# Two expert stages of one Trainium2 kernel: outputs stored as rows and summed per token, overflow in blocks of 128 rows

## The chip, the cores and the metric

One Trainium2 chip, one core. The time is the device time of one execution in microseconds (us). TensorE is called PE here, VectorE DVE, ScalarE ACT, GpSimd POOL and SyncE SP.

## What is computed

The kernel computes two blocks in float32 on 256 latent tokens (and, in the second block, 256 context tokens) of width 1024. The change lies in the two expert stages of the second block:

```python
def moe(h, router_w, router_b, w_gate, w_up, w_down):     # 16 experts, 2 per token, hidden 512
    t = h.reshape(-1, D_MODEL)
    scores = jax.nn.sigmoid(t @ router_w)
    ...                                                   # best group of 4, best 2 in it
    wts = wts / jnp.sum(wts, axis=-1, keepdims=True)
    combine = jnp.sum(jax.nn.one_hot(expert_idx, N_EXPERTS) * wts[..., None], axis=1)
    def expert(acc, p):
        wg, wu, wd, gate_col = p
        y = (jax.nn.silu(t @ wg) * (t @ wu)) @ wd
        return acc + gate_col[:, None] * y, None
    out, _ = lax.scan(expert, jnp.zeros(t.shape), (w_gate, w_up, w_down, combine.T))
    return out
```

Stage 1 takes 512 tokens (context and latent together), stage 2 the 256 latent tokens. With the inputs given, the reference's router sends to the 16 experts, in stage 1, 29, 61, 41, 37, 47, 32, 44, 51, 161, 158, 207, 50, 42, 25, 18 and 21 tokens, and in stage 2 at most 48 to any expert but two, which get 74 and 84.

## The kernel before

An expert's weights are six units of 1 MB: four for gate and up (512 of the 1024 rows each), two for down. An **item** is one expert with up to `CAP` = 64 tokens. Each expert has one **home** item; tokens past 64 go to **overflow** items of 64 rows that follow in a loop (`Fori`), the expert read from a table. A matrix product in float32 is two records in the profile, a transpose one.

`route` scores and picks, and gives each token two rows of a table in DRAM, `token_rows`; `places_of` holds their numbers. POOL then writes each token's vector to its two rows by indirect transfers (L2530). The first two items pick their tokens by a product (`gather`, L2561), the others load 64 rows (`load_rows`, L2505, ACT's queue, two transfers of 128 KB to partitions 0 to 63 and 64 to 127).

PE's order in an item (`item` in `experts`): four units of gate and up (L2587), and after each a quarter of the **scatter** of the item before (L2598: the item's output, 64 rows, times a matrix `spread` that holds for each token its weight in its column). Then it transposes `weigh` into `spread` (L2579), the hidden values (L2604) and the next item's rows (L2573), and multiplies the two down units (L2613). The 64-row operands fill half of the array's columns; two products of such a pair run side by side.

ACT: silu (L2660), copies of what was transposed (L2664, L2652, L2667), copy of the output (L2669). DVE: `weigh` from the router's weights (L2692), the hidden product (L2736), and for each scattered quarter the add to the residual `x2` with the modulation as a factor (`add`, L3135 and L3136 in stage 1, L3165 in stage 2).

SP loads the weights. The six slots of `feed` and the ten of `ahead` are a ring of 16 units: unit u is loaded when unit u-16 is used. A stage begins with 16 units loaded. Overflow items use only the six slots: a unit of the next item is loaded when the same unit of this one is used. At the end SP loads the first six units of the next stage (L191).

Early in the kernel POOL fills `token_rows` with zeros, 512 KB at a time (L1415), next to the feed-forward products of the first block (L1433).

Of the kernel before, what the change touches and what calls it, by code (L numbers as in the profile page):

```python
# [26 lines left out]
P = 128  # L27
D = 1024
# [12 lines left out]
CHOICES = 2  # L41
CAP = 64
ITEMS = 32
MOST_ROWS = (ITEMS + 2) * CAP
AHEAD = 10
BY_PRODUCTS = 2
GRID_W = 64
# [203 lines left out]
class Kit:  # L251


    def __init__(self, nc, hold):
        self.nc = nc
        self.const = hold(nc.sbuf_tensor("const", [P, KEPT_WORDS], F32))
        self.const_first = None
        self.vec = hold(nc.sbuf_tensor("vec", [P, VTILES * P], F32))
        self.bank = [hold(nc.psum_tensor(f"bank{b}", [P, 512], F32)) for b in range(8)]
        self.feed = Feed(nc, hold)  # L260
        self.tensors = 0
        self.small = {}
        self.small_loaded = hold(nc.semaphore("small_loaded"))
        self.rest_loaded = hold(nc.semaphore("rest_loaded"))
        self.token_rows = nc.dram_tensor("token_rows", (MOST_ROWS, D), F32, kind="Internal").ap()
        self.rows_zeroed = hold(nc.semaphore("token_rows_zeroed"))
        self.ahead_loaded = [hold(nc.semaphore(f"ahead_loaded{a}")) for a in range(AHEAD)]
        self.ahead_loads = [0] * AHEAD
# [2039 lines left out]
                    add(n)  # L2308


def route(kit, inp, hn, T, share, tokens, places_of):

# [6 lines left out]
    with ExitStack() as mem:  # L2319
# [5 lines left out]
        chosen = new("chosen", NT, 16)  # L2325
        full, above = new("full_items", 7), new("full_items_over", 16, 7)
        home, over, delta = new("home_row", NT, 16), new("over_row", NT, 16), new("over_shift", 16)
        first_of, part, low = new("first_row_of_expert", 16), new("row_parts", NT, 2, 16), new("lower_row", NT)
        weights, places, start, upto = share
        flat = lambda ap: ap.rearrange("p a b -> p (a b)")  # L2330
        ps = kit.bank[0][:, 0:NT * 16].rearrange("p (t n) -> p t n", t=NT)

# [60 lines left out]
        with stage(nc, "counted", "v") as (block, counted, vsem):  # L2393
            before = kit.bank[0][:, 0:NT * 16].rearrange("p (t n) -> p t n", t=NT)
            total = kit.bank[1][:, 0:16]
            fulls = -(-T // CAP) - 1

            @block.tensor
            def _(pe):
                for t in range(NT):  # L2400
                    last = pe.matmul(total, kit.c("ones"), chosen[:, t, :], start=t == 0, stop=t == NT - 1)
                for t in range(NT):
                    for s in range(t + 1):
                        last = pe.matmul(before[:, t, :], kit.c("ones") if s < t else kit.c("tri_f"), chosen[:, s, :], start=s == 0, stop=s == t)
                last.then_inc(counted, 1)

            @block.vector
            def _(dve):
                v = Signal(vsem)
                number = kit.c("count")[:, 0:16]  # L2410
                by_token = lambda ap: ap.unsqueeze(1).broadcast_to([P, NT, 16])
                v.by(dve.tensor_scalar(full[:, 0:fulls], kit.c("count")[:, 1:1 + fulls], float(CAP), 0.5, ALU.mult, ALU.add))
# [12 lines left out]
                v.link(dve, dve.scalar_tensor_tensor(delta[:, :], start[:, :], float(CAP), delta[:, :], ALU.mult, ALU.add))  # L2425
                v.link(dve, dve.scalar_tensor_tensor(over[:, :, :], places[:, :, :], CAP - 0.5, by_token(delta[:, :]), ALU.is_gt, ALU.mult))
                v.link(dve, dve.tensor_tensor(home[:, :, :], home[:, :, :], over[:, :, :], ALU.add))
                v.by(dve.tensor_tensor(part[:, :, 0, :], home[:, :, :], chosen[:, :, :], ALU.mult))
                v.link(dve, dve.scalar_tensor_tensor(part[:, :, 1, :], home[:, :, :], float(MOST_ROWS), chosen[:, :, :], ALU.subtract, ALU.mult))
                v.by(dve.tensor_reduce(den[:, :], part[:, :, 0, :], AX.X, ALU.max))  # L2430
                v.link(dve, dve.tensor_reduce(low[:, :], part[:, :, 1, :], AX.X, ALU.min))
                v.by(dve.tensor_copy(places_of[:, 0, :], den[:, :]))
                v.by(dve.tensor_scalar(places_of[:, 1, :], low[:, :], float(MOST_ROWS), None, ALU.add))


# [21 lines left out]
def experts(kit, T, table, share, tokens, add, inp, layer, places_of, ahead, spare):  # L2457
# [11 lines left out]
    weights, places, start, upto = share  # L2469


    most = EXPERTS + max(1, (CHOICES * T - 1) // CAP)
# [2 lines left out]
    with ExitStack() as mem:  # L2475
# [11 lines left out]
        with stage(nc, "units_used", "rows_written", "row_loaded", "pick_ready", "weigh_ready", "gathered", "xt_copied", "x_turned", "x_copied", "silu_ready",  # L2487
# [4 lines left out]

            def last_over(engine):
                engine.wait_ge(table_ready, 1)
                return engine.value_load(table[0:1, ITEMS:ITEMS + 1], min_val=0, max_val=most - EXPERTS - 1)


            slot = [(feed.taken + j) % SLOTS for j in range(SLOTS)]
# [181 lines left out]
            def _(dve):  # L2680
# [14 lines left out]
                def add_scattered(item, m):  # L2695
                    dve.wait_ge(scattered, item * 4 + m + 1)
                    add(dve, m, kit.bank[6][:, 0:T])
                    add(dve, FOURTH + m, kit.bank[7][:, 0:T]).then_inc(added, 1)

                def overflow_table():  # L2700
# [11 lines left out]
                    v.by(dve.tensor_scalar(table[:, ITEMS:ITEMS + 1], upto[:, 15:16], 1.0, 1.0, ALU.max, ALU.subtract))  # L2712
# [34 lines left out]
                    item(i + EXPERTS, i + (EXPERTS - 1))  # L2747
                for m in range(4):
                    add_scattered(last + EXPERTS, m)


def hgrn2(kit, x2, hn, out):
# [338 lines left out]
def second_block(kit, inp, x2, out_dram):  # L3091

    nc = kit.nc
    with ExitStack() as mem:
# [33 lines left out]
        shifts(kit, mod, 4, "norm_ffn_g_2", 0, gain)  # L3128
        norm_both(3, load_first_ahead(kit, inp, 0, ahead, range(free_early, AHEAD)))
        tokens = of_layer.enter_context(kit.sb("moe_tokens", [P, T2 // P, D]))  # L3130
        places_of = of_layer.enter_context(nc.sbuf_tensor("row_of_token", [P, 2, T2 // P], I32))
        route(kit, inp, hn[:, :, :], T2, share, tokens, places_of)

        def add_both(e, c, ps):
            e.scalar_tensor_tensor(x2[:, c, CTX], ps[:, CTX], m(5, c, 0), x2[:, c, CTX], ALU.mult, ALU.add)  # L3135
            return e.scalar_tensor_tensor(x2[:, c, LAT], ps[:, LAT], m(5, c, 1), x2[:, c, LAT], ALU.mult, ALU.add)  # L3136

        experts(kit, T2, table, share, tokens, add_both, inp, 0, places_of, ahead, hn)
        of_layer.close()

        mod = mod_later
# [10 lines left out]
        def residual(e, s, c, ps):  # L3152
# [9 lines left out]
        share = (share[0][:, 0:SEQ // P], share[1][:, 0:SEQ // P], share[2], share[3])  # L3162
        route(kit, inp, hn[:, :, 0:SEQ], SEQ, share, tokens, places_of)
        experts(kit, SEQ, table, share, tokens,
                lambda e, c, ps: e.scalar_tensor_tensor(x[:, c, :], ps, m(5, c, 1), x[:, c, :], ALU.mult, ALU.add), inp, 1, places_of, ahead, hn)  # L3165
# [72 lines left out]
```

## Time and profile before

| | |
|---|---|
| median of 3 runs | 2725.28 us (2722.91 to 2725.92) |
| the profiled execution, its own time | 2726.74 us |
| its span, first to last instruction | 2724.5 us, mean granted PE clock 0.931 |
| busy share of the span | PE 89%, PE weight load 61%, DVE 41%, ACT 19%, POOL 2% |
| DMA over the span | 487.21 MB, mean 179 GB/s |
| DMA in stages 1 and 2 | 360 to 400 GB/s in most slices |
| stage 1, first gate product to last add | 1639.9 to 2040.1 us |
| stage 2, the same | 2427.5 to 2700.7 us |

The stages of the program follow one another with a barrier between them, so a stage can be read by itself. All times "at" below are microseconds from the span's start.

### The profile page before, as it was taken

Reading aid. Unit: us, or ns where it says so; the run is one execution under the profiler, and the core shown is the slowest. Engines: PE = TensorE matmul, PEld = TensorE weight load, DVE = VectorE, ACT = ScalarE, POOL = GpSimd, SP = SyncE. Lnnn points to the kernel's source line nnn. Section 1 sums busy time; section 2 is a strip of 40 time slices with the busy share of each in tenths; the row PEclk is TensorE's granted clock in tenths of the full one; section 3 lists DMA queues with packets and bytes.
Section 4 is the critical chain, followed back from the end, with each engine's and each line's share of the span. In section 5 each row is a group of like instructions: output and inputs, shape, how many; then the busy total and the mean of one; then the engine's idle time right before and its main releaser. Section 6 shows DMA issues by size and latency. Waiting matters only on the chain. (4 is left out here: it accounts for less than half of the span.)

```text
span 2724.5 us, 35582 instructions
## 1 busy us (share of the span) xinstructions
PE 2424.0 (89%) x14207; PEld 1651.2 (61%) x14207; DVE 1122.8 (41%) x2411; ACT 530.2 (19%) x1032; POOL 57.9 (2%) x62
## 2 busy tenths in 40 slices
PE   7998977797999679999777969999988999879996
PEld 6887877786888534454774444444437567755553
DVE  1465134312000249994576134544441355223232
ACT  0133411101000010013320021111112566121111
POOL 0000022001000000000000000000000000000000
PEclk9999989898999789999788979999988999879998
DMA  7442462146442412554002229997972122369995
GB/s 241 139 139 93 142 214 94 47 141 223 155 145 72 158 31 93 186 186 166 20 1 93 92 101 385 382 394 283 362 281 78 62 79 77 153 262 392 399 394 199
DMA packets 236828, 487.21 MB, mean 179 GB/s; under 512 B 12882, under 2 KB 192132, under 8 KB 205060
## 3 DMA queue, kind: packets, MB, share of 16 engines
q1 hardware_dynamic: 220896, 458.21, 46.1%
q10 hardware_dynamic: 11604, 11.68, 1.6%
q0 software_dynamic: 4176, 15.21, 1.4%
q8 instruction: 106, 1.74, 0.3%
q14 instruction: 46, 0.38, 0.0%
HBM read 468.80 MB, written 16.25 MB: 178 GB/s over the span
## 5 line engine op out<-in xcount | busy, mean ns | idle before, releaser
L1788 PE MATMUL bank<-hn,weights 128*128 128x512 f32 x640 | 280.0, 598 | 8.6 <-PEq L164 8.6
L1788 PEld LDWEIGHTS bank<-hn,weights 128*128 128x128 f32 x640 | 121.7, 191 | 159.6 <-issue 159.6
L1861 DVE SCALAR_TENSOR_TENSOR conv_sum<-mixer_then_weights_ahead,vec,conv_sum 128x572 f32<-128x572 f32 x240 | 174.9, 819 | 0.0
L482 PE MATMUL bank<-u,weights 128*128 128x256 f32 x768 | 171.3, 380 | 1.4 <-PEq L164 1.4
L2598 PE MATMUL bank<-hn,expert_out 64*128 64x512 f32 (+1 forms) x656 | 159.2, 563 | 15.0 <-DVE x_both L3136 8.2
L3015 PE MATMUL bank<-hn,weights 128*128 128x512 f32 (+1 forms) x512 | 169.2, 488 | 0.0
L3135 DVE SCALAR_TENSOR_TENSOR x_both<-bank,mod,x_both 128x256 f32<-128x256 f32 x184 | 88.2, 480 | 193.3 <-PE bank L2598 193.1
L2587 PE MATMUL bank<-weights,gathered 128*64 128x256 f32 x1344 | 161.3, 384 | 3.0 <-DMA weights<-in_moe_w_up 0.9
L482 PEld LDWEIGHTS bank<-u,weights 128*128 128x128 f32 x768 | 145.4, 191 | 25.2 <-issue 6.5
L1433 PE MATMUL bank<-u,weights 128*128 128x256 f32 x704 | 154.3, 383 | 4.9 <-PEq L164 4.9
L1433 PEld LDWEIGHTS bank<-u,weights 128*128 128x128 f32 x704 | 135.2, 192 | 23.8 <-issue 5.1
L2587 PEld LDWEIGHTS bank<-weights,gathered 128*64 128x64 f32 x1344 | 91.2, 137 | 86.3 <-issue 43.7
L3015 PEld LDWEIGHTS bank<-hn,weights 128*128 128x128 f32 x512 | 96.0, 190 | 65.3 <-issue 58.4
L3165 DVE SCALAR_TENSOR_TENSOR x_both<-bank,mod_later,x_both 128x256 f32<-128x256 f32 x144 | 63.1, 480 | 161.9 <-PE bank L2598 159.6
L2235 PE MATMUL bank<-mixer_then_weights_ahead,weights 128*128 128x512 f32 x256 | 111.3, 595 | 0.0
L2598 PEld LDWEIGHTS bank<-hn,expert_out 64*128 64x128 f32 x656 | 50.4, 188 | 83.1 <-issue 39.8
L534 PE MATMUL bank<-u,weights 128*128 128x256 f32 x384 | 85.6, 387 | 4.8 <-DVEq L542 4.8
L3136 DVE SCALAR_TENSOR_TENSOR x_both<-bank,mod,x_both 128x256 f32<-128x256 f32 x184 | 87.5, 475 | 0.0
L2235 PEld LDWEIGHTS bank<-mixer_then_weights_ahead,weights 128*128 128x128 f32 x256 | 48.6, 191 | 60.1 <-issue 60.1
L534 PEld LDWEIGHTS bank<-u,weights 128*128 128x128 f32 x384 | 74.6, 195 | 15.6 <-DVEq L542 5.0
L573 PE MATMUL bank<-ffn_hidden,weights 128*128 128x256 f32 x352 | 77.9, 385 | 2.2 <-PEq L164 2.2
L2587 PE MATMUL bank<-mixer_then_weights_ahead,gathered 128*64 128x256 f32 x640 | 77.4, 384 | 0.0
(513 smaller groups left out, 3374.1 us busy)
## 6 DMA issues: line engine op xcount, KB each, us to landing
weights<-in_mod_w SPq DMA_DIRECT2D x48, 1024.0 KB, 7.2
weights<-in_moe_w_gate SPq DMA_DIRECT2D x42, 1024.0 KB, 9.0
weights<-in_moe_w_up SPq DMA_DIRECT2D x42, 1024.0 KB, 10.0
weights<-in_moe_w_down SPq DMA_DIRECT2D x42, 1024.0 KB, 9.5
weights<-in_w_in SPq DMA_DIRECT2D x36, 1024.0 KB, 5.0
weights<-in_ab_w_in SPq DMA_DIRECT2D x20, 1024.0 KB, 5.2
mixer_then_weights_ahead<-in_moe_w_gate SPq DMA_DIRECT2D x20, 1024.0 KB, 8.9
mixer_then_weights_ahead<-in_moe_w_up SPq DMA_DIRECT2D x20, 1024.0 KB, 9.9
```

Source lines behind the costliest of these rows:

```text
L482: last = pe.matmul(bank(n), unit[:, k, m * P:(m + 1) * P], x(k), start=k == 0, stop=k == ktiles - 1)
L534: last = pe.matmul(kit.bank[n % 4][:, 0:T], unit[:, k, m * P:(m + 1) * P], x(k), start=k == 0, stop=k == DC - 1)
L573: last = pe.matmul(kit.bank[m][:, 0:T], unit[:, k, m * P:(m + 1) * P], x(at + k), start=at + k == 0, stop=at + k == total - 1)
L1433: last = pe.matmul(kit.bank[which + n % 2][:, 0:T], unit[:, k, m * P:(m + 1) * P], x(k), start=k == 0, stop=k == DC - 1)
L1788: last = pe.matmul(tile_bank(n)[:, :], unit[:, k, lane * P:(lane + 1) * P], hn[:, k, :], start=k == 0, stop=k == DC - 1)
L1861: ins = dve.scalar_tensor_tensor(s, x, w, s, ALU.mult, ALU.add)
L2235: last = pe.matmul(kit.bank[n % 4][:, 0:T2], unit[:, k, (n % 2) * P:(n % 2 + 1) * P], x(k), start=k == 0, stop=k == DC - 1)
L2587: last = pe.matmul(bank[lane(ab), 0:256], xg[:, k, j // 2, :], unit[:, k, ab * 256:(ab + 1) * 256], start=j < 2 and k == 0, stop=j >= 2 an ...
L2598: last = pe.matmul(kit.bank[6 + ab][:, 0:T], y[lane(ab), m * P:(m + 1) * P], spread[lane(ab), :], start=True, stop=True)
L3015: last = pe.matmul(bank, units[key][:, k, lane * P:(lane + 1) * P], hn[:, k, cols], start=k == 0, stop=k == DC - 1)
L3135: e.scalar_tensor_tensor(x2[:, c, CTX], ps[:, CTX], m(5, c, 0), x2[:, c, CTX], ALU.mult, ALU.add)
L3136: return e.scalar_tensor_tensor(x2[:, c, LAT], ps[:, LAT], m(5, c, 1), x2[:, c, LAT], ALU.mult, ALU.add)
```

## The change

Both stages call a new function, `experts_by_rows`; `experts` is no longer called.

- There is no scatter, no `weigh`, no `spread`, and no add inside an item. An item's output (64 x 1024) is copied from its bank by DVE and stored back into the item's own rows of `token_rows` by ACT's queue, as two transfers of 128 KB.
- Overflow items have 128 rows (`OVER`): one load of 512 KB, products with all 128 columns of the array, one store of 512 KB.
- When all is stored, POOL brings each token's two rows back by indirect transfers into `ahead` (8 in stage 1, 4 in stage 2, 512 KB each). ACT multiplies the first by its weight, DVE multiplies the second and adds, PE transposes the sum, DVE adds it to the residual. The weights per row (`pair`) come from `weight_pairs`, six DVE operations after item 4.
- The transposed hidden values are copied by DVE instead of ACT.
- `token_rows` has 3200 rows instead of 2176, so the zero fill has 25 transfers instead of 17.
- The loop runs at least 2 overflow items (before: at least 1). A stage holds 37 semaphores instead of 27.

```diff
-MOST_ROWS = (ITEMS + 2) * CAP
+OVER = 2 * CAP
+MOST_ROWS = EXPERTS * CAP + (ITEMS - EXPERTS + 1) * OVER
 ...
-            fulls = -(-T // CAP) - 1
+            fulls = -(-(T - CAP) // over_rows)
 ...
-                v.link(dve, dve.scalar_tensor_tensor(delta[:, :], start[:, :], float(CAP), delta[:, :], ALU.mult, ALU.add))
+                v.link(dve, dve.scalar_tensor_tensor(delta[:, :], start[:, :], float(over_rows), delta[:, :], ALU.mult, ALU.add))
 ...
+def experts_by_rows(kit, T, table, share, tokens, add, inp, layer, places_of, ahead, spare):
...
+            @block.gpsimd
+            def _(pool):
...
+                pool.wait_ge(all_stored, 1)
+                for t in range(NT):
+                    for which_row in range(2):
+                        pool.indirect_dma_start(back[:, t, which_row, :], None, rows[:, :],
+                                                bass.IndirectOffsetOnAxis(ap=places_of[:, which_row, t:t + 1], axis=0)).then_inc(kit.row_back[2 * t + which_row], 16)
...
+                def gate_up_over(i, j):
+                    unit = over_arrived(pe, i, j).rearrange("p (k n) -> p k n", k=4)
+                    for k in range(4):
+                        last = pe.matmul((gate_bank, up_bank)[j % 2][:, :], xg_over[:, 4 * (j // 2) + k, :], unit[:, k, :],
+                                         start=j < 2 and k == 0, stop=j >= 2 and k == 3)
+                    last.then_inc(over_used, 1)
...
+                for at in range(EXPERTS):
+                    pe.wait_ge(x_copied, at + 1)
+                    for j in range(4):
+                        gate_up(at, j)
+                    if by_products(at + 1):
+                        gather(at + 1)
+                    if at + 1 < EXPERTS:
+                        turn_gathered(at + 1)
+                    else:
+                        turn_over(16)
+                    pe.wait_ge(hidden_ready, at + 1)
+                    for b in range(2):
+                        turned = pe.transpose(h_bank[:, b * P:(b + 1) * P], hidden[:, b:256:2], kit.c("ident"))
+                    turned.then_inc(h_turned, 1)
+                    if at >= 2:
+                        pe.wait_ge(y_copied, at - 1)
+                    pe.wait_ge(h_copied, at + 1)
+                    for j in range(2):
+                        down(at, j)
...
+                with pe.Fori(0, last + 1) as i:
+                    pe.wait_ge(over_copied, i * 2 + 2)
+                    for j in range(4):
+                        gate_up_over(i, j)
+                    turn_over(i * 16 + 32)
...
+                    for j in range(2):
+                        down_over(i, j)
+                    pe.wait_ge(over_y_by_v, i + 1)
+                    pe.wait_ge(over_y_by_a, i + 1)
...
+                    act.wait_ge(y_copied, at + 1)
+                    for ab in range(2):
+                        act.dma_start(rows[at * CAP:(at + 1) * CAP, ab * HALF:(ab + 1) * HALF], y[at % 2][lane(ab), 0:HALF]).then_inc(y_stored, 16)
...
+                act.wait_ge(y_stored, last * 16 + (32 * EXPERTS + 16))
+                act.nop().then_inc(all_stored, 1)
...
+                for t in range(NT):
+                    dve.wait_ge(weighed, t + 1)
+                    dve.wait_ge(kit.row_back[2 * t + 1], 16 * kit.rows_back)
+                    dve.scalar_tensor_tensor(back[:, t, 1, :], back[:, t, 1, :], pair[:, t, 1:2], back[:, t, 0, :], ALU.mult, ALU.add).then_inc(summed, 1)
+                    if t >= 2:
+                        add_half(0, range(4 * (t - 2), 4 * (t - 1)))
+                add_half(NT // 2 - 1, range(DC))
```

Two places in the order of the instructions. The first is PE in a home item and in the overflow loop. Before (the ring's tensor prints as `ven_mixer_then_weights_ahead`, `hn` holds scratch, `xN` counts instructions):

```order
L2587 MATMUL bank<-ven_mixer_then_weights_ahead,gathered 64x256 x8
L2598 MATMUL bank<-hn,expert_out 128x512 x2
L2579 MATMUL bank<-const,hn 128x128 x4
L2604 MATMUL bank<-const,expert_hidden 128x128 x2
L2573 MATMUL bank<-const,hn 128x128 x4
L2613 MATMUL bank<-ven_mixer_then_weights_ahead,hidden_turned 64x512 x8
```

The first two of these rows come four times in an item. With the change, first a home item, then the loop's body (L2908 to L2916) and what follows it:

```order
L2886 MATMUL bank<-ven_mixer_then_weights_ahead,hn 64x256 x32
L2878 MATMUL bank<-const,hn 128x128 x4
L2934 MATMUL bank<-const,expert_hidden 128x128 x2
L2894 MATMUL bank<-ven_mixer_then_weights_ahead,hidden_turned 64x512 x8
L2908 MATMUL bank<-weights,hn 128x512 x16
L2902 MATMUL bank<-const,hn 128x128 x8
L2950 MATMUL bank<-const,expert_hidden 128x128 x4
L2916 MATMUL bank<-weights,hidden_turned 128x512 x8
L2965 MATMUL bank<-const,ven_mixer_then_weights_ahead 128x128 x32
```

The eight scatter products and four transposes are gone from an item; a loop item has half as many gate and up products, each 128 x 512, and as many down products, each 128 wide; 32 transposes stand behind the loop (stage 1).

The second is ACT's queue, in the last home item and the loop (L2975 is the load of overflow rows, L3008 and L3019 are the stores):

```order
L2999 ACTIVATE silu_gate<-bank 128x256
L2992 COPY hn<-bank 128x512 x2
L2975 DMA hn<-token_rows 128x1024
L3008 DMA token_rows<-hn 64x512 x2
```

```order
L3012 ACTIVATE silu_gate<-bank 128x512
L2992 COPY hn<-bank 128x512 x2
L2975 DMA hn<-token_rows 128x1024
L3016 COPY hn<-bank 128x512
L3019 DMA token_rows<-hn 128x1024
```

Every item now has a load and a store on that queue, where before it had the load alone.

## Rows read from the trace of the kernel before

**Rows 1.** Windows, all engines: us, busy of PE, PEld, DVE, ACT, POOL, PEclk, DMA, GB/s

```profile
1820.00:1880.00 60.00, 60.00 (x384) 27.87 (x385) 28.32 (x75) 9.44 (x19) 0.00 (x0) 1.00 1.02 392
1880.00:1900.00 20.00, 20.00 (x134) 9.48 (x132) 10.27 (x28) 2.89 (x6) 0.00 (x0) 1.00 0.37 152
2500.00:2560.00 60.00, 60.00 (x433) 31.07 (x428) 17.75 (x44) 9.61 (x21) 0.00 (x0) 1.00 1.02 394
```

**Rows 2.** Timeline of PE, stage 1: first and second overflow item

```profile
1906.38 1.90 PE L2587 MATMUL bank<-weights,gathered 128*64 128x256 f32 x16
...
1918.80 0.64 PE L2573 MATMUL bank<-const,hn 128*128 128x128 f32 x4
1919.43 3.65 PE L2613 MATMUL bank<-weights,hidden_turned 128*64 128x512 f32 x16
1922.91 1.90 PE L2587 MATMUL bank<-weights,gathered 128*64 128x256 f32 x16
```

**Rows 3.** Timeline of PE, stage 2: start of the first overflow item

```profile
2660.36 1.90 PE L2587 MATMUL bank<-weights,gathered 128*64 128x256 f32 x16
```

**Rows 4.** Timeline of SP: the last two home units, stage 1, then stage 2

```profile
1858.70 3.27 SPq L2453 DMA_DIRECT2D mixer_then_weights_ahead<-in_moe_w_down  x2
...
2623.54 2.59 SPq L2453 DMA_DIRECT2D weights_ahead<-in_moe_w_down  x2
```

**Rows 5.** DMA issues of 1860:1900 and 2624.9:2630: count, KB, us to landing

```profile
mixer_then_weights_ahead<-in_moe_w_down SPq DMA_DIRECT2D x1, 1024.0 KB, 10.5
...
weights_ahead<-in_moe_w_down SPq DMA_DIRECT2D x2, 1024.0 KB, 30.8
```

**Rows 6.** DMA queues of 1965:1972, then 1972:1976: packets, MB, share of 16 engines

```profile
q1 hardware_dynamic: 407, 2.99, 101.0%
...
q1 hardware_dynamic: 128, 0.93, 78.2%
q10 hardware_dynamic: 159, 0.26, 24.5%
```

**Rows 7.** Timeline of PE, 1639: first item of stage 1, without scatter

```profile
1639.92 7.13 PE L2587 MATMUL bank<-weights,gathered 128*64 128x256 f32 x64 [0.68 <-ACT gathered L2652]
```

**Rows 8.** Timeline of PE, 1050:1054: products with 128 columns, 512 wide

```profile
1049.57 4.88 PE L1788 MATMUL bank<-hn,weights 128*128 128x512 f32 x11
```

**Rows 9.** Timelines of the ends of stage 1 and stage 2

```profile
2022.35 0.58 ACT L2669 COPY expert_out<-bank 128x512 f32<-128x512 f32 x1 [1.74 <-PE bank L2613]
...
2039.67 0.48 DVE L3136 SCALAR_TENSOR_TENSOR x_both<-bank,mod,x_both 128x256 f32<-128x256 f32 x1
...
2691.93 0.58 ACT L2669 COPY expert_out<-bank 128x512 f32<-128x512 f32 x1 [1.96 <-PE bank L2613]
...
2699.86 0.88 DVE L3165 SCALAR_TENSOR_TENSOR x_both<-bank,mod_later,x_both 128x256 f32<-128x256 f32 x2 [1.33 <-PE bank L2598]
```

**Rows 10.** One line each: DVE and PE shapes, indirect transfers, landing of the zero fill

```profile
L2530 POOL DMA_INDIRECT token_rows<-moe_tokens,row_of_token x8: 950/952/1007, 1631.7 to 1640.6; - x8
...
DMA to landing us min/median/max: 3.1/9.9/18.2
...
L2095 DVE TENSOR_TENSOR x_dt<-mixer_then_weights_ahead,dt 128x1024 f32<-128x1024 f32 x8 | 9.4, 1221 | 3.2 <-PE bank L2071 3.2
...
L319 DVE COPY out_tokens<-bank 128x512 f32<-128x512 f32 x2 | 1.4, 692 | 3.3 <-PE bank L307 3.3
...
L307 PE MATMUL bank<-const,hn 128*128 128x128 f32 x16 | 3.6, 423 | 4.5 <-PEq L164 4.5
```

**Rows 11.** Windows as in Rows 1: PE with idle time between its products

```profile
460.00:480.00 20.00, 16.95 (x190) 16.15 (x191) 6.99 (x11) 3.77 (x7) 9.27 (x8) 1.00 0.48 165
440.00:460.00 20.00, 14.83 (x208) 14.12 (x208) 11.10 (x21) 2.66 (x5) 3.67 (x3) 0.91 0.16 49
1600.00:1620.00 20.00, 17.85 (x86) 17.88 (x87) 3.92 (x14) 4.76 (x8) 0.00 (x0) 0.51 0.00 0
```

More of the change, by code:

```diff
@@ L265, in __init__ @@
         self.token_rows = nc.dram_tensor("token_rows", (MOST_ROWS, D), F32, kind="Internal").ap()
+        self.row_back = [hold(nc.semaphore(f"row_back{b}")) for b in range(2 * (2 * SEQ // P))]
+        self.rows_back = 0
         self.rows_zeroed = hold(nc.semaphore("token_rows_zeroed"))
@@ L2308, in _, with route @@
                     add(n)
-def route(kit, inp, hn, T, share, tokens, places_of):
+def route(kit, inp, hn, T, share, tokens, places_of, over_rows):
     nc = kit.nc
@@ L2327, in route @@
         home, over, delta = new("home_row", NT, 16), new("over_row", NT, 16), new("over_shift", 16)
-        first_of, part, low = new("first_row_of_expert", 16), new("row_parts", NT, 2, 16), new("lower_row", NT)
-        weights, places, start, upto = share
+        first_of = new("first_row_of_expert", 16)
+        weights, places, start, upto, part, high, low = share
         flat = lambda ap: ap.rearrange("p a b -> p (a b)")
@@ L2411, in _ @@
                 by_token = lambda ap: ap.unsqueeze(1).broadcast_to([P, NT, 16])
-                v.by(dve.tensor_scalar(full[:, 0:fulls], kit.c("count")[:, 1:1 + fulls], float(CAP), 0.5, ALU.mult, ALU.add))
+                v.by(dve.tensor_scalar(full[:, 0:fulls], kit.c("count")[:, 0:fulls], float(over_rows), CAP + 0.5, ALU.mult, ALU.add))
                 v.by(dve.tensor_scalar(first_of[:, :], number, float(CAP), None, ALU.mult))
@@ L2429, in _ @@
                 v.link(dve, dve.scalar_tensor_tensor(part[:, :, 1, :], home[:, :, :], float(MOST_ROWS), chosen[:, :, :], ALU.subtract, ALU.mult))
-                v.by(dve.tensor_reduce(den[:, :], part[:, :, 0, :], AX.X, ALU.max))
+                v.by(dve.tensor_reduce(high[:, :], part[:, :, 0, :], AX.X, ALU.max))
                 v.link(dve, dve.tensor_reduce(low[:, :], part[:, :, 1, :], AX.X, ALU.min))
-                v.by(dve.tensor_copy(places_of[:, 0, :], den[:, :]))
+                v.by(dve.tensor_copy(places_of[:, 0, :], high[:, :]))
                 v.by(dve.tensor_scalar(places_of[:, 1, :], low[:, :], float(MOST_ROWS), None, ALU.add))
@@ L2468, in experts @@
     assert UNITS % RING == 0
-    weights, places, start, upto = share
+    weights, places, start, upto, _, _, _ = share
     most = EXPERTS + max(1, (CHOICES * T - 1) // CAP)
@@ L2494, in last_over @@
                 engine.wait_ge(table_ready, 1)
-                return engine.value_load(table[0:1, ITEMS:ITEMS + 1], min_val=0, max_val=most - EXPERTS - 1)
+                return engine.value_load(table[0:1, ITEMS:ITEMS + 1], min_val=1, max_val=most - EXPERTS - 1)
             slot = [(feed.taken + j) % SLOTS for j in range(SLOTS)]
@@ L2711, in overflow_table @@
                     v.by(dve.tensor_copy(table[:, EXPERTS:ITEMS], which[:, :]))
-                    v.by(dve.tensor_scalar(table[:, ITEMS:ITEMS + 1], upto[:, 15:16], 1.0, 1.0, ALU.max, ALU.subtract))
+                    v.by(dve.tensor_scalar(table[:, ITEMS:ITEMS + 1], upto[:, 15:16], 2.0, 1.0, ALU.max, ALU.subtract))
                     v.link(dve, dve.tensor_tensor(skipped[:, :], number, skipped[:, :], ALU.subtract))
@@ L3130, in second_block, with add_both @@
         tokens = of_layer.enter_context(kit.sb("moe_tokens", [P, T2 // P, D]))
+        row_parts = lambda NT: [of_layer.enter_context(kit.sb(name, [P, *shape])) for name, shape in (
+            ("row_parts", (NT, 2, 16)), ("higher_row", (NT,)), ("lower_row", (NT,)))]
+        share = (*share, *row_parts(T2 // P))
         places_of = of_layer.enter_context(nc.sbuf_tensor("row_of_token", [P, 2, T2 // P], I32))
[L3132 to L3138, printed above, removed]
+        route(kit, inp, hn[:, :, :], T2, share, tokens, places_of, OVER)
+        def add_both(e, who, c, ps):
+            return e.scalar_tensor_tensor(x2[:, c, (CTX, LAT)[who]], ps, m(5, c, who), x2[:, c, (CTX, LAT)[who]], ALU.mult, ALU.add)
+        experts_by_rows(kit, T2, table, share, tokens, add_both, inp, 0, places_of, ahead, hn)
         of_layer.close()
@@ L3161, in second_block @@
         places_of = of_layer.enter_context(nc.sbuf_tensor("row_of_token_later", [P, 2, SEQ // P], I32))
[L3162 to L3165, printed above, removed]
+        share = (share[0][:, 0:SEQ // P], share[1][:, 0:SEQ // P], share[2], share[3], *row_parts(SEQ // P))
+        route(kit, inp, hn[:, :, 0:SEQ], SEQ, share, tokens, places_of, OVER)
+        experts_by_rows(kit, SEQ, table, share, tokens,
+                lambda e, who, c, ps: e.scalar_tensor_tensor(x[:, c, :], ps, m(5, c, 1), x[:, c, :], ALU.mult, ALU.add), inp, 1, places_of, ahead, hn)
         of_layer.close()
```

255 lines of the change are left out of this document (added).

## The prediction

> **What bounds the kernel now.** The windows come first, because the changed stages can be bound by two things at once. In stage 1's home items PE is busy without a gap and the DMA engines are full as well; the same holds in stage 2 [rows 1]. So the question for each stage is which would wait if the other were faster. The timeline of PE gives an item of stage 1 as 16.53 us, from one gate product to the next at the same place [rows 2]. In stage 2 the 16 home items take 2427.5 to 2660.4, 14.6 us each [rows 3]. The engine that would wait is seen in SP's timeline together with the time to landing: in stage 1 the last home unit (issued as the second of a pair, at about 1861.6) lands 10.5 us later, at 1872.1, and PE needs it only at about 1904, one down unit before the 1906.4 of [rows 2]. In stage 2 the same unit is issued at about 2625.7 and lands 30.8 us later, at 2656.5, and PE starts the next item at 2660.4 [rows 3 to 5]. Stage 2 is thus at the limit of the transfers already, with nothing to spare; stage 1 is bound by PE and has some 30 us to spare at its end. The dip of 1880:1900, where the DMA is busy 37% [rows 1], is the same fact: home and first overflow units were all there.
>
> Away from row loads the SP queue moves 2.99 MB in 7 us, 0.427 MB/us [rows 6]. A unit of 1.049 MB costs 2.46 us.
>
> **Home items.** Gone from an item are eight scatter products and four transposes. Without a scatter the four gate and up units take 7.1 us [rows 7]. Four transposes are 0.6 and two 0.3; the down units, from 1919.43 to 1922.91, are 3.5 [rows 2]. The waits for the hidden product and for the copy of the hidden values, which had scatter and transposes as cover, are now bare, some 0.6 us. Together 12.1 us for an item on PE. DVE and ACT have less than that. But an item's six units alone take 14.8 us of transfers, so from the time when the 16 units loaded ahead are used up, PE waits and the transfers set the pace in both stages. What the change adds to them decides, and that is the store: 2 x 128 KB for each item, 15 pairs before the last home unit lands. No row shows a store like it. Its bytes alone are 0.26 MB, 0.6 us. The nearest row is the load of rows, with the same size, queue and partitions: in the 4 us of 1972:1976 the SP queue moves 0.93 MB, which is 2.2 us of its pace, so the pair costs 1.8 us, three times its bytes [rows 6]. I take 1.3 us, a little above the middle, because shape and queue are those of the load and only the direction differs: 15 x 1.3 = 20 us. Ends: 9 and 27 us.
>
> The Trainium skill ("DMA: Bandwidth & Descriptors", section "Anatomy of one DMA — SWDGE (gpsimd) path") has a transfer cost about 2 us of fixed time, mostly the receipt, and beyond that bytes/436e9; by that the pair takes 0.6 us from the others and the whole sum would be near 2723. The row of the loads speaks against it.
>
> Home items then end 1.8 us (one down unit on PE) after the last unit. Stage 1: 1872.1 + 20 + 1.8 = 1893.9, where it was 1906.4: **12.5 earlier**. Stage 2: 2656.5 + 20 + 1.8 = 2678.3, where it was 2660.4: **17.9 later**. There PE's saving is worth nothing.
>
> **Overflow items.** The router's counts leave three experts over 64 in stage 1: 161, 158 and 207 have 97, 94 and 143 tokens over. In blocks of 64 that is 2+2+3 = 7, in blocks of 128 it is 1+1+2 = 4. In stage 2, 10 and 20 tokens over are 2 items either way. Products with 128 columns and 512 wide come every 0.43 us a record [rows 8]. 32 records of gate and up are 13.7 us, 16 of down 6.9. Twelve transposes at 0.13 are 1.5 [rows 2]. The copy of the hidden values (128 x 512) is 0.7 us with a hand-over of 0.1, and so is the copy of the output, for which PE now waits before the next item [rows 10]. Sum 13.7 + 6.9 + 1.5 + 0.8 + 0.8 = 23.7, with the loop's branch 24.0 us, against 14.8 us of transfers: PE bound, ends 23 and 26. One us goes for the first unit's arrival. Stage 1: 1893.9 + 1 + 4 x 24 = 1990.9, where the last down product ended at 2022.3: **31.4 earlier**. Stage 2: 2678.3 + 1 + 2 x 24 = 2727.3, where it was 2691.9: **35.4 later**. A block of 10 or 20 rows costs here what a full one costs.
>
> **The end of a stage.** Before, it is the last scatter with its adds: 2022.3 to 2040.1 is 17.8 us, 2691.9 to 2700.7 is 8.8 us [rows 9]. Now: copy 0.8; store of 512 KB 3.1 (the shortest landing of the zero fill's same size); hand-over to POOL 0.3; indirect transfers, issued every 1.27 us (8.9 us from first to last of 8), 7 gaps = 8.9 in stage 1, 3 gaps = 3.8 in stage 2; the last one's landing 3.1, taken as the store's; DVE 128 x 1024 1.2; eight transposes 1.8 at the pace of the kernel's last ones; eight adds 0.4 apart, 3.2; hand-overs 0.3 [rows 9, 10]. That is 22.7 and 17.6 us. ACT's scaling of the first row hides behind the second's transfer; the first half's adds hide behind the later transfers in stage 1. The end costs **4.9 more** in stage 1 and **8.8 more** in stage 2, each give or take 3. Ten more semaphores to clear at a barrier I put at 0.7 us a stage, 1.4 in all (an estimate between 0 and 2).
>
> **At nothing:** the eight more zero transfers (4.2 MB, about 10 us) lie beside the first block's feed-forward, whose PE stretch runs on for 100 us; without that cover they would cost their 10 us. The weight pairs (DVE, under 3 us once) lie in item 4, where DVE has most of its time free.
>
> **Sum.** Stage 1: -31.4 + 4.9 = -26.5. Stage 2: +35.4 + 8.8 = +44.2. With 1.4 for the barriers the change is +19.1 us, from a profiled 2726.74 to 2745.8; on the median, 1.5 lower, 2744. What stage 1 gains, stage 2 gives back and more, because its two overflow items are nearly empty, its end is longer, and its home items were never PE's to shorten.
>
> **The rivals.**
> *Stores are cheap (the other side).* Each us less for a pair takes 15 us off each stage, 30 us in all. At 0.66 us a pair the change is worth nothing; below that it is faster. At the bytes alone, 0.6, it gives 2723; if stores ran wholly beside the loads, 2705. For it: stores write DRAM, loads read it. Against: the DMA share is at its top already [rows 1], and the same shape in the load costs 1.8. 0.29 in all, split below.
> *The clock falls.* In the later home items PE is busy about two thirds of the time. With 17 of 20 us busy the clock granted was 1.00, with 14.8 it was 0.91, and once at the lower level it stayed at 0.51 through 20 us with 17.9 busy [rows 11]. The home pace would not mind much, transfers set it, but if the overflow loop begins at 1.2 GHz and stays so for 20 us, 10 us of work is lost in each stage: 2764. I give it 0.15. The Trainium skill says so too ("TensorE: Matmul & The Clock Gate", "What's actually happening": "the default state is throttled, and activity releases the throttle"); by that rule the first loop item would be the slow one.
> *The items aren't fewer.* Seven blocks of 64 could be seven experts with one each; then 7 x 24 would stand for 4 x 24 and the time be 2816. The router's counts speak against it: 0.02.
>
> **How the numbers follow.** The forecast as worked out has 0.54. A measurement of this kernel can tell about 0.2%, 5.5 us, from no change. Cheap stores lie on both sides of that: 0.17 faster by over 0.2%, 0.12 within it. The rest is slower: 0.71. The range reaches from cheap stores with some help of the loop's low end (20 below for stores at 0.6, 6 for items of 23, in part: 2714) to stores at 1.8 with a part of the clock's loss (15 + 9: 2768).
>
> **What would show it.** Right: PE with gaps on weights in the later home items of both stages; home items of stage 2 ending near 2678 and of stage 1 near 1894; loop items of 24 us; from the last down product to the last add 23 and 18 us; the SP queue's pace in the windows dented twice an item. Wrong: home items of stage 2 ending before 2665 (stores cheap), a granted clock of 0.5 in the loop's first item, loop items other than 23 to 26 us, or more than four and two of them.

## The result, and the profile after

The changed kernel takes **2735.05 us** (median of 6 runs, 2730.88 to 2737.51) against 2725.6 before (median of 6, 2722.91 to 2727.09): a ratio of **1.0035**, with a 95% interval of 1.0022 to 1.0048. It is slower, as forecast, by half of the forecast amount: 9.5 us where the sum had 19.1. The stated range, 2714 to 2768, holds it. The profiled execution took 2737.32 us, with a span of 2735.4 (2724.5 before).

The first view of the kernel after is the timeline of PE (start, us, line, operation, tiles, shape, count, idle time before and what ended it): start of stage 1, its last home item with the first overflow item, then an early and two later home items of stage 2 and its first overflow item.

```profile
1641.41 7.13 PE L2886 MATMUL bank<-weights,hn 128*64 128x256 f32 x64 [0.68 <-issue]
...
1882.67 3.65 PE L2894 MATMUL bank<-mixer_then_weights_ahead,hidden_turned 128*64 128x512 f32 x16 [0.56 <-issue]
1888.23 13.99 PE L2908 MATMUL bank<-weights,hn 128*128 128x512 f32 x32 [1.91 <-issue]
...
1904.54 7.13 PE L2916 MATMUL bank<-weights,hidden_turned 128*128 128x512 f32 x16 [0.79 <-DVE hidden_turned L3079]
1913.12 12.28 PE L2908 MATMUL bank<-weights,hn 128*128 128x512 f32 x28 [1.45 <-DVE hn L3082]
...
2415.64 7.08 PE L2886 MATMUL bank<-weights_ahead,hn 128*64 128x256 f32 x64
...
2427.82 7.08 PE L2886 MATMUL bank<-weights_ahead,hn 128*64 128x256 f32 x64
...
2521.17 1.95 PE L2886 MATMUL bank<-weights_ahead,hn 128*64 128x256 f32 x16 [0.60 <-DMA weights_ahead<-in_moe_w_gate]
2524.77 1.95 PE L2886 MATMUL bank<-weights_ahead,hn 128*64 128x256 f32 x16 [1.65 <-DMA weights_ahead<-in_moe_w_up]
...
2538.20 1.95 PE L2886 MATMUL bank<-weights_ahead,hn 128*64 128x256 f32 x16 [0.67 <-DMA weights_ahead<-in_moe_w_gate]
...
2642.40 2.84 PE L2908 MATMUL bank<-weights,hn 128*128 128x512 f32 x6 [1.73 <-DVE hn L3068]
```

Read the last brackets first. In a later home item PE now waits for a DMA at its gate and up units, so the transfers set the pace; in the loop item (L2908) no wait names a DMA, so PE sets it. Stage 2's home items come in two kinds. While the units loaded ahead last, an item is 12.2 us (2415.64 to 2427.82), PE's own pace. Once they are used up, which is from about the eighth item on, it is 17.0 us (2521.17 to 2538.20). Before, every one took 14.6. Over all 16 the mean is 15.1.

The same in the windows of the kernel after (columns as in [rows 1]):

```profile
1640.00:1700.00 60.00, 56.48 (x418) 33.80 (x420) 8.41 (x20) 6.68 (x12) 2.85 (x3) 1.00 1.01 381
1820.00:1880.00 60.00, 44.00 (x302) 23.66 (x304) 4.61 (x9) 3.29 (x7) 0.00 (x0) 0.97 1.02 407
1940.00:1985.00 45.00, 42.01 (x114) 19.98 (x113) 3.45 (x5) 3.93 (x7) 0.00 (x0) 1.00 0.86 289
1985.00:2015.00 30.00, 9.13 (x35) 6.50 (x34) 12.10 (x21) 5.55 (x5) 7.95 (x8) 0.57 0.44 158
2500.00:2560.00 60.00, 44.24 (x302) 22.86 (x300) 5.30 (x10) 2.91 (x6) 0.00 (x0) 1.00 1.02 400
```

Beside [rows 1], PE fell from 60.00 to 44 busy of 60 us at the same DMA share of 1.02: in these stretches the removal of scatter products bought idle time of PE. The granted clock was 1.00 and 0.97 there, almost wholly the upper level.

The ends of both stages, from the timeline of all engines:

```profile
1986.42 0.69 DVE L3082 COPY hn<-bank 128x512 f32<-128x512 f32 x1 [7.32 <-PE bank L2916]
1987.29 0.36 ACTq L3019 DMA_DIRECT2D token_rows<-hn  x1
1990.24 0.98 POOL L2839 DMA_INDIRECT mixer_then_weights_ahead<-token_rows,row_of_token  x1 [346.75 <-ACTq L3021]
...
1999.39 0.93 POOL L2839 DMA_INDIRECT mixer_then_weights_ahead<-token_rows,row_of_token  x1 [0.30 <-issue]
2005.42 1.27 DVE L3093 SCALAR_TENSOR_TENSOR mixer_then_weights_ahead<-mixer_then_weights_ahead,weight_pair 128x1024 f32<-128x1024 f32 x1
2006.76 1.97 PE L2965 MATMUL bank<-const,mixer_then_weights_ahead 128*128 128x128 f32 x8 [0.79 <-DVE mixer_then_weights_ahead L3093]
2008.76 3.23 DVE L3485 SCALAR_TENSOR_TENSOR x_both<-bank,mod,x_both 128x256 f32<-128x256 f32 x8 [0.49 <-PE bank L2965]
...
2690.89 0.69 DVE L3082 COPY hn<-bank 128x512 f32<-128x512 f32 x1 [7.32 <-PE bank L2916]
...
2707.57 3.23 DVE L3514 SCALAR_TENSOR_TENSOR x_both<-bank,mod_later,x_both 128x256 f32<-128x256 f32 x8 [2.06 <-PE bank L2965]
```

The end of stage 1 has no work to hide behind: the copy, the store and its landing (1986.4 to 1990.2), eight gathers in 10 us, then the landing of the last one, 6.0 us from its issue at 1999.39 to the 2005.42 at which DVE can weigh its rows. The indirect transfers' line (L2839) in its own view:

```profile
DMA to landing us min/median/max: 4.2/5.6/6.1
```

Cut at these marks, and at those of [rows 2, 3, 7, 9] for the kernel before, the two executions compare so (us; the predicted column holds the working's own terms, the 1 us for the loop's first unit with the home items):

| | before | predicted | after |
|---|---|---|---|
| stage 1, first gate product to the loop | 266.5 | 255.0 | 246.8 |
| stage 1, loop | 115.9 (7 items) | 96 | 98.1 (4 items) |
| stage 1, end to the last add | 17.8 | 22.7 | 25.7 |
| stage 2, home items | 232.9 | 251.8 | 241.3 |
| stage 2, loop | 31.5 (2 items) | 48 | 48.4 (2 items) |
| stage 2, end | 8.8 | 17.6 | 20.0 |

Stage 1 gained 29.6 us (400.2 to 370.6) and stage 2 lost 36.5 (273.2 to 309.7). The other 4.0 us of the span lie outside: stage 1 begins 1.5 later, the stretch between the stages is 1.7 longer and what follows stage 2 is 0.8 longer. Part of it is the wait ahead of the first instruction behind a stage. The DVE row behind stage 1 reads before

```profile
2042.57 0.24 DVE L1697 SCALAR_TENSOR_TENSOR mod_gain<-mod_later,vec 128x8 f32<-128x8 f32 x2 [2.42 <-PEq L164]
```

and after

```profile
2015.18 0.24 DVE L1700 SCALAR_TENSOR_TENSOR mod_gain<-mod_later,vec 128x8 f32<-128x8 f32 x2 [3.19 <-PEq L165]
```

so 0.8 us more; behind stage 2 the same wait goes from 2.42 to 3.48, 1.1 more. Both stand at a barrier that has ten more semaphores to clear; no run varied these alone. The remaining 2.2 us are within what such stretches differ by from one profiled execution to the next: in the changed kernel and the eight kernels below that do the same work ahead of stage 1, the stage begins anywhere from 1636.0 to 1645.0.

What stood behind the home items is seen in the DMA queues, two us at a time. At 2532.94 a pair of row loads is issued (L2808), at 2538.29 a pair of stores (L3008). Both move 2 x 128 KB, in two transfers of 64 partitions each. They land 5.1 to 9.4 and 6.1 to 9.1 us after issue, so the load fills 2536 to 2542 and the store 2542 to 2546. Queue q1 is SP's (weights), q10 ACT's (rows); the windows are 2534:2536, 2536:2538, 2538:2540, 2540:2542, 2542:2544 and 2544:2546:

```profile
q1 hardware_dynamic: 116, 0.83, 99.7%
...
q1 hardware_dynamic: 91, 0.66, 89.4%
q10 hardware_dynamic: 50, 0.10, 15.4%
...
q1 hardware_dynamic: 75, 0.56, 83.5%
q10 hardware_dynamic: 74, 0.12, 19.6%
...
q1 hardware_dynamic: 96, 0.70, 92.3%
q10 hardware_dynamic: 36, 0.04, 7.4%
...
q1 hardware_dynamic: 99, 0.70, 84.1%
q10 hardware_dynamic: 73, 0.13, 17.1%
...
q1 hardware_dynamic: 93, 0.70, 82.4%
q10 hardware_dynamic: 86, 0.13, 17.4%
```

During the load the weights move 1.92 MB in 6 us where 2.49 is their pace: 0.57 MB lost for 0.26 moved, **1.4 us**. During the store they move 1.40 in 4 us against 1.66: 0.26 lost for 0.26 moved, **0.6 us**. The store costs its bytes; the load costs twice its bytes. The item adds up: six units of 2.46 us, 1.4 and 0.6 are 16.8, and most of the later items take 16.8 to 17.2.

The same lines say where the load's second half goes. Its own packets take hardly more than the store's: 15.4, 19.6 and 7.4% of a window against 17.1 and 17.4%. It is the weights' packets that take longer beside it: 75 of them fill 83.5% of 2538:2540, and 99 fill 84.1% of 2542:2544. That is 0.36 us of one engine for a packet beside the load and 0.27 beside the store; with neither (2534:2536) it is 0.28. The next item repeats it: 76 packets fill 84.7% of 2555:2557, beside its load, and 100 fill 85.3% of 2559:2561, beside its store.

### The profile page after: what moved, and what is told of

Same layout as the page of the kernel before. It is cut to its first block and busy times, and to the rows that moved or that the text cites. A ratio compares the mean times of both kernels' runs of the same rounds, so it can differ in the third digit from the quotient of the medians.

```text
span 2735.4 us, 32508 instructions
## 1 busy us (share of the span) xinstructions
PE 2313.8 (85%) x13065; PEld 1629.1 (60%) x13065; DVE 927.1 (34%) x1860; ACT 483.9 (18%) x923; POOL 73.8 (3%) x82
## 3 DMA queue, kind: packets, MB, share of 16 engines
q1 hardware_dynamic: 218304, 439.33, 44.2%
## 5 line engine op out<-in xcount | busy, mean ns | idle before, releaser
L2886 PE MATMUL bank<-weights,hn 128*64 128x256 f32 x768 | 90.9, 385 | 23.8 <-DMA weights<-in_moe_w_up 14.0
L3062 DVE TENSOR_TENSOR expert_hidden<-silu_gate,bank 128x256 f32<-128x256 f32 x32 | 13.5, 421 | 284.9 <-PE bank L2886 284.9
L2886 PE MATMUL bank<-mixer_then_weights_ahead,hn 128*64 128x256 f32 x640 | 76.7, 389 | 24.1 <-DMA mixer_then_weights_ahead<-in_moe_w_up 13.2
L2886 PE MATMUL bank<-weights_ahead,hn 128*64 128x256 f32 x640 | 75.1, 382 | 21.6 <-DMA weights_ahead<-in_moe_w_up 12.6
L2886 PEld LDWEIGHTS bank<-weights,hn 128*64 128x64 f32 x768 | 58.3, 138 | 58.4 <-DMA weights<-in_moe_w_up 19.5
L2908 PE MATMUL bank<-weights,hn 128*128 128x512 f32 x192 | 84.0, 595 | 9.4 <-DVE hn L3082 5.8
L537 PEld LDWEIGHTS bank<-u,weights 128*128 128x128 f32 x384 | 74.6, 195 | 15.6 <-DVEq L545 5.0
L2886 PEld LDWEIGHTS bank<-mixer_then_weights_ahead,hn 128*64 128x64 f32 x640 | 47.8, 139 | 56.3 <-DMA mixer_then_weights_ahead<-in_moe_w_up 18.4
L2886 PEld LDWEIGHTS bank<-weights_ahead,hn 128*64 128x64 f32 x640 | 47.3, 137 | 52.4 <-DMA weights_ahead<-in_moe_w_up 17.6
```

What stands on the lines that cost most here:

```text
L537: last = pe.matmul(kit.bank[n % 4][:, 0:T], unit[:, k, m * P:(m + 1) * P], x(k), start=k == 0, stop=k == DC - 1)
L2886: last = pe.matmul(bank[lane(ab), 0:256], xg_home[:, k, j // 2, :], unit[:, k, ab * 256:(ab + 1) * 256], start=j < 2 and k == 0, stop=j >= ...
L2908: last = pe.matmul((gate_bank, up_bank)[j % 2][:, :], xg_over[:, 4 * (j // 2) + k, :], unit[:, k, :], start=j < 2 and k == 0, stop=j >= 2 ...
L3062: dve.tensor_tensor(hidden[:, 0:256], sg[:, 0:256], up_bank[:, 0:256], ALU.mult).then_inc(hidden_ready, 1)
```

## The experiments

The theory at this point: home items are bound by transfers, a load pair costs about 1.5 us of the weights' pace and a store pair about 0.6. The rivals: the store has a dearer price that something else gave back; or the loads are cheap too and the pace has another cause.

**Home outputs not stored** (`e1_no_store`):

```
-    for ab in range(2):
+    for ab in range(2 if at == EXPERTS - 1 else 0):
```

This kernel leaves out the stores of home items 0 to 14 in both stages and the waits for them, so its sums read old rows.

> The changed kernel without the stores of home items 0 to 14 in both stages (the sums read old rows, so the output is not the reference's). 30 pairs of 128 KB stores go. Theory A, a store pair costs only its bytes (0.65 us): about 20 us less than the changed kernel, 2715. Theory B, it costs the 1.3 us of the prediction and the home items were faster for another reason (a deeper backlog makes the weights cheaper): about 39 us less, 2696. In the trace, A has a home item of 16.4 us where it is 17.0.

Measured: 2713.43 us (2708.87 to 2717.58), ratio 0.9951 (0.9935 to 0.9968). That is 21.6 below the changed kernel for 30 pairs, 0.7 us each. In the profiled executions the home stretches of the two stages (246.8 and 241.3 in the table) are 9.9 and 7.1 shorter, 0.6 us a pair. A home item took 16.5 us, which its PE timeline shows, again with its gate products released by a DMA:

```profile
1759.77 1.95 PE L2886 MATMUL bank<-mixer_then_weights_ahead,hn 128*64 128x256 f32 x16 [0.58 <-DMA mixer_then_weights_ahead<-in_moe_w_gate]
...
1776.27 1.95 PE L2886 MATMUL bank<-mixer_then_weights_ahead,hn 128*64 128x256 f32 x16 [0.75 <-DMA mixer_then_weights_ahead<-in_moe_w_gate]
```

**Home outputs stored twice**, the second time to a table of its own (`e2_twice_store`):

```
     eng.dma_start(rows[at * CAP:(at + 1) * CAP, ...], y[at % 2][lane(ab), 0:HALF])
+    for ab in range(2):
+        act.dma_start(kit.copies[at * CAP:(at + 1) * CAP, ...], y[at % 2][lane(ab), 0:HALF])
```

> Each home item's output is stored a second time, to a table of its own. 30 more pairs. Theory A (0.65 us a pair): 2735 + 20 = 2755, home items of 17.6 us. Theory B (1.3 us): 2774, home items of 18.3 us.

Measured: 2750.67 (2747.57 to 2752.31), ratio 1.0096 (1.0079 to 1.0112): 15.6 for 30 more pairs, 0.5 us each; the home stretches are 8.8 and 9.3 longer, 0.6 a pair. With the first run, a pair is 0.5 to 0.7 us from both sides. A price of 1.3 is refuted.

**Rows loaded twice**, the second time to a tile that nobody reads (`e3_twice_load`):

```
     eng.dma_start(xt[lane(ab), 0:HALF], rows[...])
+    for ab in range(2):
+        eng.dma_start(second[lane(ab), :], rows[at * CAP:(at + 1) * CAP, ab * HALF:(ab + 1) * HALF])
```

> Each home item's rows are loaded twice, the second time to a tile that nobody reads. 28 more pairs. Theory A, loads cost 1.6 us a pair (dips in the transfer rate beside loads, none beside stores): 2735 + 45 = 2780, home items of 18.6 us. Rival, the dips have another cause and a load costs its bytes: 2735 + 18 = 2753.

Measured: 2777.57 (2775.57 to 2779.15), ratio 1.0193 (1.0176 to 1.021): 42.5 for 28 pairs, 1.5 us each, and the home stretches say the same (18.9 and 22.9 longer). The same bytes in the same shape on the same queue cost 2 to 3 times as much as loads as they do as stores.

**The load as one transfer over all partitions** (`e4_one_load`). A row's two halves go to neighbouring partitions; the copy that follows the transposes puts the columns in their order:

```
-    for ab in range(2):
-        eng.dma_start(xt[lane(ab), 0:HALF], rows[at*CAP:(at+1)*CAP, ab*HALF:(ab+1)*HALF])
+    eng.dma_start(xt[:, 0:HALF], rows[at*CAP:(at+1)*CAP, :].rearrange("r (a n) -> (r a) n", a=2))
...
-    act.copy(xg[:, 0:HALF], x_bank[:, :])
+    act.copy(xg_home, x_bank[:, :].rearrange("p (c s a) -> p c a s", c=FOURTH, a=2))
```

> The 64 rows of a home item come in one transfer of 256 KB over 128 partitions (row r's halves on partitions 2r and 2r+1; ACT's copy puts the columns in order) instead of two transfers of 128 KB to 64 partitions each. Theory C, the price of a load lies in its shape: 28 loads at 0.7 instead of 1.6 us, 2735 - 25 = 2710, home items of 16.1 us. Rival, it lies in reading these rows from DRAM: no change, 2735.

Measured: 2710.55 (2707.32 to 2714.32), ratio 0.9949 (0.9932 to 0.9966): 24.5 below the changed kernel for 28 loads, 0.9 us each. The home stretches give less, 12.3 and 7.9 shorter, 0.7 each; the profiled execution also reaches stage 1 5.5 us earlier, which the edit can't have done. What is left of the load's price is 0.6 to 0.8, about as for a store. The PE timeline shows an item of 16.03 us:

```profile
1769.83 1.95 PE L2885 MATMUL bank<-mixer_then_weights_ahead,hn 128*64 128x256 f32 x16 [0.57 <-DMA mixer_then_weights_ahead<-in_moe_w_gate]
...
1785.86 1.95 PE L2885 MATMUL bank<-weights,hn 128*64 128x256 f32 x16 [0.37 <-DMA weights<-in_moe_w_gate]
```

The load issued at 2509.24 shows in the queues at 2511:2513, 2513:2515 and 2515:2517:

```profile
q1 hardware_dynamic: 112, 0.81, 97.8%
q10 hardware_dynamic: 15, 0.03, 4.0%
...
q1 hardware_dynamic: 86, 0.63, 76.6%
q10 hardware_dynamic: 89, 0.18, 23.7%
...
q1 hardware_dynamic: 109, 0.80, 96.8%
q10 hardware_dynamic: 40, 0.05, 6.9%
```

In the middle one 86 weight packets fill 76.6%, 0.29 us each: beside this load they no longer take longer.

**Stage 1 changed, stage 2 as before** (`e5_mixed`):

```
-    route(..., OVER);  experts_by_rows(kit, SEQ, ...)
+    route(..., CAP);   experts(kit, SEQ, ...)
```

> Stage 1 as changed (rows, blocks of 128), stage 2 as before (scatter, blocks of 64). If the stages are independent, stage 1 keeps its 29.6 us gain and stage 2 gives back its 36.5: 2735 - 37 = 2698, faster than both kernels. Rival, the stages' differences are not additive (the clock or the state of the transfers at the start of stage 2 differs): nearer to 2725.

Measured: 2696.03 (2694.14 to 2700.4), ratio 0.989 (0.9875 to 0.9906), 30 us below the kernel before. The table above gives -29.6 for stage 1: the stages add up, and stage 2 alone is the loss. Its home items are back at 14.6 us in the PE timeline:

```profile
2471.00 1.90 PE L2590 MATMUL bank<-weights_ahead,gathered 128*64 128x256 f32 x16
...
2485.61 1.90 PE L2590 MATMUL bank<-weights,gathered 128*64 128x256 f32 x16
```

**Stage 2 by rows, but overflow in blocks of 64** (`e6_rows_blocks_64`: a second version of `experts_by_rows` with 64 columns in the loop, called for stage 2, and `route(..., CAP)` there).

> Stage 2 keeps the rows and the sum at the end, but has overflow blocks of 64, with the products of a home item. Theory: a block of 128 costs PE 24.2 us whatever it holds; a block of 64 costs what its transfers take, about 15 to 16 us, so stage 2 gains 2 x 8.5 = 17 us: 2718. Rival, the loop's chain (copies, stores, waits of the last item) sets its time, and little is gained: over 2728.

Measured: 2719.39 (2716.48 to 2724.52), ratio 0.9973 (0.9962 to 0.9983), which is 0.0062 or 17 us below the changed kernel's. The PE timeline has both overflow items:

```profile
2640.10 1.95 PE L3252 MATMUL bank<-weights,hn 128*64 128x256 f32 x16 [1.72 <-DVE hn L3408]
2642.53 1.95 PE L3252 MATMUL bank<-weights,hn 128*64 128x256 f32 x16 [0.48 <-DMA weights<-in_moe_w_up]
...
2657.39 1.95 PE L3252 MATMUL bank<-weights,hn 128*64 128x256 f32 x16 [1.44 <-DVE hn L3422]
...
2668.94 3.65 PE L3260 MATMUL bank<-weights,hidden_turned 128*64 128x512 f32 x16 [0.52 <-DVE hidden_turned L3419]
```

The last down product ends at 2672.6, 32.5 us after the loop began, against 48.4. An item with 10 or 20 rows costs 15 to 17 us in blocks of 64, with waits for DMA between its products, and 24 in blocks of 128, bound by PE.

**Blocks of 64 in both stages** (`e9_rows_64_both`: the same function in stage 1 too).

> Rows and the sum at the end in both stages, overflow blocks of 64 in both, so the block size alone is undone. Stage 1 then has seven overflow items at the transfers' pace (16.6 to 17 us, as measured for stage 2's in the run before) instead of four at 24.5: 117 instead of 98 us, 2719 + 19 = 2738. If the seven items run at PE's pace of 13 us because the loads are few, it is 2711 instead.

Measured: 2739.03 (2734.86 to 2747.79), ratio 1.0052 (1.0038 to 1.0066). Rows and final sum alone thus cost 14 us. Larger blocks give 0.0079 of the time back in stage 1 (beside `e6_rows_blocks_64`), 21 us, and cost 17 in stage 2. In the profiled execution stage 1's seven items take 116.0 us, 16.6 each, where four of 128 rows take 98.1; the end of the stage is 29.2 where it is 25.7.

**The mixed kernel with the one-transfer load in both stages** (`e7_mixed_one_load`: `e5_mixed`, with the edit of `e4_one_load` in both functions).

> Stage 1 as changed, stage 2 as before, and the rows of home items (and of stage 2's overflow items) in one transfer over 128 partitions. If the single transfer is cheaper (1.6 to 0.7 us), stage 1 gains 12 us on the mixed kernel, and stage 2, where transfers and PE are level, up to 5: about 2683. If the shape does not matter: 2698.

Measured: **2682.27** (2679.47 to 2685.02), ratio **0.9837** (0.9823 to 0.9851). It beats both kernels, the one before by 0.0163 of its time, 44 us, and the changed one by 53.

**The kernel before with the one-transfer load** (`e8_before_one_load`).

> The kernel before, with the rows of an item in one transfer over 128 partitions. Theory: a cheaper load is worth something only where transfers set the pace. Stage 1 is PE bound there (16.5 us an item), stage 2 has transfers and PE level in its home items and waits for weights only in its two overflow items: 0 to 4 us less, 2722 to 2726. Rival: a load holds up PE in another way too (its rows arrive late for the transposes); then about 28 + 7 loads at 0.9 us show in both stages, 2700.

Measured: 2718.65 (2714.72 to 2723.67), ratio 0.998 (0.997 to 0.9989), 4.8 us less and not the 25 of the same edit in the changed kernel. PE covers the load in stage 1 there, and in stage 2 the home items leave little to gain (in `e7_mixed_one_load` they are still 14.6). The forecast was 0 to 4. In the profiled execution the home stretches are the 266.5 and 232.9 of the kernel before. Stage 2's two overflow items, where PE waits for weights in the kernel before, take 29.4 in place of 31.5, and the ends of the stages, the first of which waits for a last load of rows, are 1.4 and 0.7 shorter.

## Why the prediction was half right

**Right: what binds.** "Stage 2 is thus at the limit of the transfers already" and "PE's saving is worth nothing" there held: PE's own pace came out at 12.2 us an item (12.1 in the working) while the units loaded ahead lasted, and then the items were 17.0 with PE idle a quarter of the time, so that the 16 took 8.4 us more than before. Stage 1 gained (29.6, predicted 26.5) and stage 2 lost (36.5, predicted 44.2). `e5_mixed` shows the two as separate sums.

**Right: the loop.** "24.0 us" an item came out as 24.5 and 24.2, four and two of them; the rival that the items aren't fewer is gone. That near-empty blocks pay in full is shown by `e6_rows_blocks_64`.

**Wrong: the price of the store.** The failed step is "I take 1.3 us, a little above the middle, because shape and queue are those of the load and only the direction differs". The direction was what mattered: 0.5 to 0.7 us by `e1_no_store` and `e2_twice_store`, 0.6 in the queue windows, against 1.5 for the load (the working read 1.8 from its row). With 0.65 in place of 1.3, each stage's 15 pairs are 9.8 us less; the home items came out 8.2 and 10.5 below the forecast. The sum would have been 19.1 - 19.5, no change. The prediction's own mark for cheap stores, home items of stage 2 ending before 2665, could not have caught it: with 0.65 its own working gives 2668.5, and counted from the start of the stage in the kernel before they ended at 2667.

The Trainium skill ("DMA: Bandwidth & Descriptors", section "Anatomy of one DMA — SWDGE (gpsimd) path") puts what a transfer takes beyond its fixed part at bytes/436e9, for transfers issued by gpsimd; these pairs go by ACT's queue. For the stores the traces agree all the same (0.6 for 0.26 MB). For loads to half of the partitions they don't: 1.5 for the same bytes.

**Why it was still slower.** Small terms were too low and give most of it back. The ends are 25.7 and 20.0 us where 22.7 and 17.6 stood: "the last one's landing 3.1, taken as the store's" was 4.2 to 6.1 for an indirect transfer. The loops are 2.1 and 0.4 longer. Barriers and other stretches came to 4.0 where 1.4 stood; 1.8 of it is the two barriers, and the rest is no more than what differs between executions. Together, with the home items' -8.2 and -10.5: 3.0 + 2.4 + 2.1 + 0.4 + 2.6 - 18.7 = -8.2, which takes the forecast 19.1 to the 10.9 by which the span grew. So "at 0.66 us a pair the change is worth nothing" failed by these same terms. That the kernel came out slower, as forecast, is to that extent luck: the dear store, from which the forecast had its sign, wasn't there, and errors elsewhere had the other sign.

**The clock rival** cost nothing like its 10 us a stage. With PE busy 44 of 60 us the granted clock was 0.97 to 1.00, and the first loop item ran at the pace of the others (13.99 us for its 32 gate and up products, 13.7 predicted; 24.9 us to the next item, 24.5 being the mean of the four). But the clock did fall for a few us within the home items, once in each stage, behind the longest wait. In stage 2 that is

```profile
2599.41 3.01 PE L2886 MATMUL bank<-weights,hn 128*64 128x256 f32 x16 [2.17 <-DMA weights<-in_moe_w_up]
```

3.01 us for what takes 1.95, and the windows 2600:2602 and 2600:2610 show it:

```profile
2600.00:2602.00 2.00, 2.00 (x14) 0.97 (x10) 0.00 (x0) 0.00 (x0) 0.00 (x0) 0.54 1.03 434
2600.00:2610.00 10.00, 9.18 (x52) 4.77 (x48) 1.54 (x3) 0.58 (x1) 0.00 (x0) 0.83 1.02 410
```

The waits of up to 1.7 us at the other units brought no such fall. A longer one alone doesn't decide it: in `e2_twice_store` there are waits of 2.54 us in stage 1's home items and 2.00 ahead of its loop, and the products behind them take their usual 1.95 and 13.99. In `e3_twice_load`, `e4_one_load` and `e5_mixed` it struck the first loop item of stage 1, behind an idle 2.00 us ahead of it; in the last of them the item reads

```profile
1885.93 15.69 PE L2908 MATMUL bank<-weights,hn 128*128 128x512 f32 x32 [2.00 <-issue]
```

15.69 in place of 13.99. So the rival's mechanism exists, at 1.7 us and not at 10. In the ends of the stages the clock was low for longer: 0.57 of full speed over 30 us in stage 1 with PE busy 9 of them, and 0.64 over 2690:2711 in stage 2 with 4.7 busy. That costs little, as only transposes are left to run (eight in 1.97 us, where the loop has eight in 1.12). The Trainium skill's rule that the default state is the throttled one ("TensorE: Matmul & The Clock Gate", "What's actually happening") is borne out in these ends; in the home items waits of up to 1.7 us left the clock where it was.

**Open.** Why two loads to 64 partitions each make the weights' packets slower, and one over 128 doesn't, no run settles. It could be the half set of partitions, the second transfer, or the order of reading: each of the two takes every second 2 KB of the rows in DRAM, the single one takes all of them in a row.

## What to carry to other kernels

- Ask for each stage which resource is level with PE before you cut PE's work. The same edit gained 29.6 us in one stage and lost 36.5 in the other; a version of the code for each stage was worth 39 us against the change.
- Price a transfer in the units of the one that it competes with, and by direction. A row of the same shape in the other direction is a bound and no estimate.
- A block twice as wide pays only if it is filled: it was worth 21 us where 3 experts had 94 to 143 tokens over and cost 17 where they had 10 and 20.

## What the hardware showed that was not expected

- A pair of 128 KB loads, each to 64 partitions, takes 1.4 to 1.5 us from a full weight queue, the same rows in one transfer over 128 partitions 0.7 to 0.9 less, and a pair of stores 0.5 to 0.7. Beside such a load pair a packet of the weights holds its engine for 0.36 us in place of 0.27 to 0.28.
- Such a price counts only where the transfers set the pace: the same edit is worth 24.5 us in the changed kernel and 4.8 in the one before.
- Gathers of 512 KB by indirect transfer are issued every 1.3 us and land 4.2 to 6.1 us after issue. A stage that ends on them waits that long for the last one.
